# A two-layer bidirectional recurrence model on eight cores: the order of each pipeline slot rewritten for TensorE, ScalarE, VectorE and GpSimd, five PSUM banks in one ring, values projected per head

## What was changed

Each `slot` now has two orders, one for slots with an HGRN projection and one for all others (retention slots, and the last slots, where nothing is projected). The same lists set the order of the PSUM groups. Functions that worked on both directions or both of a pair take an argument and are called for each apart (`clamps`, `gated_keys`, `keys`, `rotate`, `cosines`, `sines`, `gate_sums`, `outputs`); the chain of state updates is cut into pieces that stand between other work.

The three banks `pj` and the two banks `pA` become one ring of five. In slots 6 to 40 a group takes the bank that was used longest ago out of five, elsewhere out of the first three, and banks 3 and 4 serve the norms. HGRN scores become two groups of the ring, `s0` and `s1`, with no zeroing beforehand. Values are projected for every head in its own slots: 32 matmuls of 128 columns, one group `v`, one reduction and one centring of 128x512; their weights come in eight loads per layer of half the size. In slots without an HGRN projection ACT computes Silu of the output gate in one step, and DVE's product falls away.

```diff
-        self.value = self.gate if self.gate is not None and item(self.gate)[1] % 2 == 0 else None
+        self.value = self.gate
@@ count_events
+    used = [0, 1, 2, 3, 4]
+    for key in order:
+        b = [b for b in used if b < 3 or key in wide][0]
+        used.remove(b)
+        used.append(b)
@@ PE, values
-                for half in range(2):
...
-                    for c in range(2):
...
-                            m = pe.matmul(po[:, c * 256:(c + 1) * 256], lhsT=hT[:, kc, c0:c0 + 128], rhs=w[:, kc, :],
+                for c in range(4):
...
+                        m = pe.matmul(po[:, c * 128:(c + 1) * 128], lhsT=hT[:, kc, c0:c0 + 128], rhs=w[:, kc, :],
@@ ACT, output_logits
-                ac.activation(out=sgg[:, :], in_=pg[:, :], func=AF.Sigmoid).then_inc(s["pj_act"], 1)
+                ac.activation(out=sgg[:, :], in_=pg[:, :],
+                              func=AF.Sigmoid if Slot(t).hgrn_proj is not None else AF.Silu).then_inc(s["pj_act"], 1)
@@ ACT, slot: with an HGRN projection
...
+                        keys_out(l, t, 3)
+                    gate_logits(l, t, 0)
+                    gate_logits(l, t, 1)
+                    query_logits(l, t)
+                    output_logits(l, t)
+                    decays(l, t, 0)
+                    keys_out(l, t, 2)
+                    head_square(l, t)
+                    decays(l, t, 1)
+                    log_gates(l, t, 0)
+                    values_out(l, t)
+                    head_root(l, t)
+                    log_gates(l, t, 1)
...
@@ DVE, output_silu
-                if j is None:
+                if j is None or Slot(t).hgrn_proj is None:
@@ POOL, slot: without one
+                    load_ada(l, t)
...
+                    state_copies(l, t, 2)
+                    gated_keys(l, t, 0)
+                    decay_sums(l, t, 2)
+                    gated_keys(l, t, 1)
+                    rotated(l, t)
+                    slot_loads(l, t)
+                    state_copies(l, t, 3)
+                    decayed_queries(l, t)
+                    decay_sums(l, t, 3)
...
+                    output_scale(l, t)
```

More of the change, by code:

```diff
@@ L1149, in values_out @@
             def values_out(l, t):
-                j = Slot(t).gate
-                if j is None:
+                j = Slot(t).value
+                if j is None or plain(l, j) is None:
                     return
@@ L2312, in _heads_w @@
     for c0 in (1536, 3584):
[L2313 to L2314 removed]
+        for h in range(4):
+            parts.append(_tile_w(W, [c0 + 128 * h]))
     return np.concatenate(parts, axis=1)
```

550 lines of the change are left out of this document (334 added, 216 removed).

## The computation

```python
qa, zf, zb, ia, ga, qb, kb, vb, gb = jnp.split(h @ p["w_in"], IN_OFFSETS, axis=-1)
lg_f, k_f = hgrn_gate(zf, p["lb"][0])          # log(lb + (1-lb) sigmoid(z)), (1-lb) sigmoid(-z)
lg_b, k_b = hgrn_gate(zb, p["lb"][1])
o_a, S_a = bidirectional_scan(silu(qa), k_f, k_b, ia, lg_f, lg_b, s0_h)
o_a = head_norm(o_a) * silu(ga)
o_b, S_b = bidirectional_scan(rope(qb), rope(kb), rope(kb), vb, gam_f, gam_b, s0_r)
o_b = head_norm(o_b, center=True) * silu(gb)
x = x + g_m * (jnp.concatenate([o_a, o_b], axis=-1) @ p["w_out"])
x = x + g_f * ((silu(gate) * up) @ w_down)     # gate, up from the second norm
```

## Where the time went without the edit

| what | us |
|---|---|
| three runs | 2821.64, 2846.85, 3131.27 (median 2846.85) |
| profiled execution, its own time | 2823.66 |
| its span (slowest core, core 0) | 2822.5 |
| spans of the eight cores | 2799.2 to 2822.5 |
| recurrent parts, PE busy | 412.30 of 560 (200 to 760 us), 413.16 of 555 (1560 to 2115 us) |
| feed-forward parts, PE busy | 511.85 of 520 (900 to 1420 us), 570.20 of 593 (2230 to 2823 us) |

### One profiled run, no edit

One profiled execution on the slowest core, in us unless ns is written; L12 is line 12 of the kernel. 1 busy time (PEld: TensorE's weight loads), 2 busy tenths in 40 slices (PEclk: granted clock), 3 DMA queues, 4 the chain that ended last, 5 costly groups with the idle time before them and its releaser, 6 DMA issues.

```text
span 2822.5 us, 46149 instructions; the slowest of 8 cores (2799.2 to 2822.5 us)
## 1 busy us (share of the span) xinstructions
PE 2338.3 (83%) x14452; PEld 1181.9 (42%) x14712; DVE 1361.5 (48%) x2642; ACT 1310.2 (46%) x2124; POOL 804.3 (28%) x924
## 2 busy tenths in 40 slices
PE   2568677777589999999987777878668999999997
PEld 1235344533344444444444533445333444444443
DVE  3667777777532322222226767677763232222222
ACT  4745757566542423232336575756665132232221
POOL 0244767566410000000005466655651000000000
PEclk9789799988799999999998978999888999999999
DMA  8554454543456565564526435355223656565453
GB/s 254 118 91 91 88 101 81 114 88 72 113 150 194 169 195 186 194 187 149 179 76 128 87 75 111 69 102 96 55 93 119 215 153 218 167 195 188 149 172 127
DMA packets 138637, 381.67 MB, mean 135 GB/s; under 512 B 12448, under 2 KB 35232, under 8 KB 135968
## 3 DMA queue, kind: packets, MB, share of 16 engines
q1 hardware_dynamic: 111904, 300.04, 33.6%
q0 software_dynamic: 26496, 78.65, 16.8%
HBM read 421.64 MB, written 74.45 MB: 176 GB/s over the span
## 4 chain that ended last, share of the span: by engine, by line
PE 68%; ACT 11%; DVE 7%; issue 7%; DMA 4%; POOL 2%; DVEq 0%; another core or an unknown queue 0%; SPq 0%; ACTq 0%; POOLq 0%
PE pj L762 57%; PE pj L794 3%; DVE u_s L1533 3%; PE pA L777 2%; DMA rh_s<-ada_w 1%; ACT L1280 1%; ACT hT_s L1120 1%; ACT rh_s L1280 1%; DMA rh_s<-w_up_b 1%; PE pO L910 1%; ACT L1300 1%; PE pO L899 1%; PE pj L813 1%; DMA tn_s<-ada_w 1%; ACT rsh_s L1300 1%
## 5 line engine op out<-in xcount | busy, mean ns | idle before, releaser
L762 PE MATMUL pj<-hT_s,rh_s 128*128 128x512 bf16 x3448 | 767.0, 381 | 20.3 <-ACT hT_s L1120 11.7
L762 PEld LDWEIGHTS pj<-hT_s,rh_s 128*128 128x128 bf16 x3520 | 345.3, 98 | 437.4 <-issue 28.6
L1799 DVE TENSOR_TENSOR rh_s<-pj,u_s 128x512 bf16<-128x512 f32 x220 | 152.2, 692 | 572.8 <-PE pj L762 490.0
L762 PE MATMUL pj<-rh_s 128*128 128x512 bf16 x1725 | 390.4, 379 | 3.7 <-DVE rh_s L1799 1.9
L1408 ACT ACTIVATE u_s<-pj 128x512 f32<-128x512 f32 x220 | 130.7, 594 | 454.2 <-PE pj L762 453.9
L762 PEld LDWEIGHTS pj<-rh_s 128*128 128x128 bf16 x1760 | 171.5, 98 | 209.2 <-issue 3.0
L1533 DVE SCALAR_TENSOR_TENSOR u_s<-u_s,g_s,pP 128x128 f32<-128x128 f32 x624 | 216.1, 346 | 79.4 <-PE pP L835 17.9
L762 PE MATMUL pj<-hT_s,hw_s 128*128 128x512 bf16 x934 | 227.4, 395 | 17.2 <-ACT kt_s L1126 11.8
L762 PE MATMUL pj<-hT_s,gw_s 128*128 128x512 bf16 x589 | 202.2, 499 | 17.2 <-ACT rsh_s L1300 11.0
L1706 DVE SCALAR_TENSOR_TENSOR rr_s<-pj,small_s,rr_s 128x512 f32<-128x512 f32 x96 | 72.1, 751 | 212.7 <-PE pj L762 207.3
L762 PE MATMUL pj<-hT_s,rr_s 128*128 128x512 bf16 x608 | 160.3, 404 | 2.9 <-issue 0.9
(11 more groups left out here) (183 smaller groups left out, 3545.1 us busy)
## 6 DMA issues: line engine op xcount, KB each, us to landing
rh_s<-w_up_b SPq DMA_DIRECT2D x220, 512.0 KB, 4.1
rh_s<-w_down_b SPq DMA_DIRECT2D x80, 704.0 KB, 4.1
w_up_b<-w_up POOLq DMA_DIRECT2D x44, 512.0 KB, 7.0
tn_s<-ada_w POOLq DMA_DIRECT2D x80, 256.0 KB, 7.7
rh_s<-w_out_b SPq DMA_DIRECT2D x40, 512.0 KB, 4.5
rr_s<-xT SPq DMA_DIRECT2D x8, 2048.0 KB, 11.2
ro_s<-rope SPq DMA_DIRECT2D x32, 512.0 KB, 4.9
w_down_b<-w_down POOLq DMA_DIRECT2D x16, 704.0 KB, 7.3
```

The lines of the kernel that those rows point to most:

```text
L762: i = pe.matmul(po[:, :], lhsT=w[:, kc, :], rhs=src[:, kc, :], start=(kc == 0), stop=(kc == nk - 1))
L1799: ve.tensor_tensor(out=act[:, j, :], in0=pu[:, :], in1=gate[j % 2], op=ALU.mult).then_inc(s["pj_dve"], 1)
```

## On the chip

Change in run time: -6.0%.

The changed kernel takes 0.9397 of the time before (95% interval 0.9352 to 0.9442): 6.0% less, 2653 us where the execution profiled before took 2823.66. The prediction was 2709 us (4.1% less), with a range of 2640 to 2795. The medians of all runs, 2789.46 and 2839.68 us, lie closer together, since in many of them one die ran at a lower clock; the ratio leaves those out, and of e5, whose profile is such a run, the other die (cores 0 to 3) is read.

A forecast was written before the change was run, and what follows sets the result against it. Engines waiting in a circle bounded H slots, DVE nearly alone R slots. Savings of 50 us (H), 46 (R) and 19 (slots 7 to 9), 115 in all, took 2823.66 to 2709 us; range 2640 to 2795.

The forecast's parts named there:

- The circle of the H slots: H slots: engines waiting for each other from late zf to gated keys; opening it was to save 8.4 us a stretch.
- The bound that takes its place: H slots: POOL's 15.0 and DVE's 15.4 us of own work were to make slots 22 to 24 take 15.9.
- the collision: H slots: each of six scans and gated queries waits 0.55 us for POOL and holds POOL up 0.45.
- Slot 20: First slot of an H stretch, without scan or gated query: taken at 13.5 us, midway to 16.8.
- R slots: R stretches: DVE's sum falls from 13.05 to 11.0 us a slot, saving 7.6 a stretch, 46 in six.
- Slots 0 to 6 keep their banks and their bounds: Start of each layer's slots: no time saved, 0 us.
- Slots 7 to 9: Both layers: 92.1 us less six slots of 12.2, so 19 us saved.
- Values at 2.0 us a slot: PE, every head: 32 value matmuls of 128 columns take 2.0 us, between bounds of 1.8 and 2.4.
- A: H slots: collisions cost little and ACT's 12.79 us bounds, slot about 13.4; 2643 us in all, chance 0.18.
- B: H slots: each of six instructions holds POOL its whole 0.69 us, nothing saved there; 2759 us in all, chance 0.22.
- C: PE: work behind `end` waits for POOL's output scale, taking 4 us per R stretch and all H gain; 2783 us, chance 0.10.
- D: H slots: six DVE instructions each wait 1.64 us behind long POOL instructions; 2881 us in all, slower, chance 0.05.

The follow-up runs named there:

- e5: Changed kernel with the two gated-query products taking the decays alone (one SBUF input, query left out); ratio 0.9359 to the kernel before.
- e1: Changed kernel with the old order in every slot on all engines, five banks, values per head and Silu kept; ratio 0.9977 to the kernel before.
- e2: Changed kernel with the old order only in slots without an HGRN projection; ratio 0.9690 to the kernel before.
- e6: Changed kernel with one more POOL clamp at the end of each H slot from slot 10 on; ratio 0.9505 to the kernel before.
- e8: Changed kernel with one more ACT copy at the end of each H slot from slot 10 on; H stretch 69.7 us, no interval for its ratio.
- e4: Changed kernel with Sigmoid on ACT and the output-gate product on DVE again in slots without an HGRN projection; ratio 0.9485 to the kernel before.
- e3: Changed kernel with the ring cut to its first three banks in all slots, new orders kept; ratio 1.0460 to the kernel before.
- e9: Changed kernel with slots 5, 15, 25, 35 running DVE's four scans right behind `end` and POOL reordered there; ratio 0.9396 to the kernel before.
- e12: Changed kernel with the four scans early in slots 5, 15, 25, 35 and POOL's long instructions behind the gated keys; ratio 0.9429 to the kernel before.

## Review

### Why the prediction was right, and where it missed

- **The circle of the H slots opens: right.** e1 closes it again (H 84.0), e2 keeps it open (68.3).
- **The bound that takes its place, POOL's and DVE's own work: right in kind, too dear in size.** POOL is busy 13.55 of 13.60 us, and e6 to e8 name it. The mis-sized term is the collision, taken as 0.55 us on DVE and 0.45 on POOL. In the slots 22 to 24 and their likes the six instructions took 2.55 us more than 0.69 each, and POOL's instructions 1.64 more than the shortest of their kind: 0.43 and 0.27 each. POOL's sum, 12.32 with at most 0.3 of collision already in it, is then 13.7 to 14.0 us, and the slot takes 14.0 (POOL was busy for 13.3 of it in the mean of these slots); the prediction had 15.0 for POOL, 15.4 for DVE and 15.9 with hand-overs. The copy on which the step rested had lost 0.26, and that, not 0.45, was the mean.
- **Slot 20, taken midway between a sum and the old length: 13.5 against 12.2.** Slot 21 was met (14.2 and 14.2) by luck: it is the mean of 12.75 in layer 1 and 15.56 in layer 0, where a gated query of 3.56 us stands.
- **R slots: the sum was near in slots 26 to 29, and slot 25 was missed.** Slots 27 to 29 took 11.7 for 12.2, slot 26 14.3 for 14.0, and e4 shows DVE on the path. For slot 25 the sum was made for DVE alone, "as POOL has less to do: 15.3"; POOL's wait of 7.51 us was in no term. That costs 3.3 us in six slots, 20 us; slots 26 to 29 gave 8 back. The other 8 of the 21 us by which the R stretches missed come from the length before: 73.5 us in the earlier trace rows, 72.1 over the eight cores by the cut used here. And the cause named, fewer DVE instructions, needs the order: e1 and e2 have them too, with R stretches of 73.9 and 77.5.
- **"Slots 0 to 6 keep their banks and their bounds": wrong by 28 us.** Slots 0 to 5 keep their three banks (slot 6 already takes from five), but the orders changed there too. e1 and e2 put slots 0 to 5 on the H order; slot 6, an R slot, takes 25.5 us in both layers with the new R order and 32.9 in e2. In slots 0 to 5, where the pipeline is not yet full, the new order pays with three banks: 182.9 us in the changed kernel and 182.0 in e3.
- **Slots 7 to 9: 12.4 saved of 19.** They were taken at 12.2 each and take 13.1.
- **Values at 2.0 us a slot: right.** 32 matmuls of 128 columns take 1.95 at a granted clock of 1.00:

```profile
430.63 1.95 PE L845 MATMUL pj<-hvw_s,hT_s 128*128 128x128 bf16 x32
```

- **The rivals.** A's time (2643) is near the result, its mechanism is not: ACT does not bound the H slot (e8). B (the pair held for a whole DVE instruction) would leave the H slots at 16.8. C's wait exists, PE's outputs behind `end` at 41.8 us [the waits above], about half of it from slot 40 on, but it ate no H gain. Its sign, the output scale as the releaser of `end`, stands at the head of slot 26 in all six R stretches of every core, 2.0 us in the mean, so that C has a part in the miss of slot 25. D's long waits exist as single events of 3.6 to 3.7 us, not as the rule; with 0.61 us more on POOL, e6, they reach 6.41.

In sum the H slots gave 46 us more than forecast, the early slots 28 more, the R stretches 21 less and slots 7 to 9 7 less. So the total stands as near as it does partly because misses cancel. At 2653 us it lies inside the stated range but below 2675 to 2742, the bounds that the prediction gave to its own mechanism.

### What to carry to other kernels

Work out each engine's list with its waits inside the slot, such as POOL's wait of 7.5 us in slot 25, and do it for every kind of slot, the ones at the ends of a stretch and at the start of the pipeline too: the sum of one engine's instructions alone is only a lower bound. Where the pipeline is full, an order and the buffers that it needs are one change; with one of them undone the change read -0.2% or +4.6%, whole -6.0%. Where DVE and POOL share work, count a POOL list without pauses as a wait on DVE, 2 to 6 us here; moving the two apart in one slot (e9 to e12) gained nothing.

### What was not expected of the hardware

A DVE instruction that meets POOL does not always get its turn behind POOL's running instruction. In slots 11, 21 and 31 of layer 0 a gated query of 0.69 us took 3.54 to 3.57 us in all 24 cases on the eight cores, while POOL went through two DMA issues and three other instructions without a pause; in 9 of the 16 slots 25 and 2 of the 16 slots 15 a scan took 3.7 (the expectation of e9 counts all eleven as slots 25). At other places DVE's turn came after one instruction. The Trainium skill says of a VectorE instruction with two SBUF inputs and a GpSimd instruction that reads SBUF that the second one to issue is fully blocked until the first finishes (SBUF — State Buffer, section Summary: rules for kernel authors); here DVE stayed blocked for a run of up to five. What decides between the two was not settled: in slot 11 the query waited through POOL's two DMA issues, the clean 6.41 us scan arrived 0.11 us behind the start of the state copy, and the scan of 2.11 us, which got its turn, 0.34 us behind it.
